# A decoder layer on 8 cores: S5's inputs loaded first, and the lag matrices computed ahead of chunk 0's norm

### Which function is being tuned?

```python
h = layer_norm(x, ln_in_g, ln_in_b)              # D = 1024, SEQ = 2048
z = h @ w_in                                     # 1536 columns: S5 | x_lru | gate
# S5: 32 groups x 16 channels, 64 complex states each
dt = exp(log_dt); mag = exp(dt * a_re)
abar = mag * (cos(dt * a_im) + i sin(dt * a_im))
q = (abar - 1) / a
bbar = q[..., None] * b
h_t = abar * h_{t-1} + bbar u_t
y = Re(c h) + d * u;  y = gelu(y);  y = y * sigmoid(y @ w_glu + b_glu)
# RG-LRU: conv of width 4, gates, h_t = a_t h_{t-1} + mult_t * (ig * xc), times gelu(gate)
y = [rms_norm(y_s5) ; rms_norm(y_lru)]
h = layer_norm(ALPHA * h + y @ w_mix_out)
h = layer_norm(ALPHA * h + CrossAttn(h, layer_norm(mem)))
h = layer_norm(ALPHA * h + square(relu(h @ w_ff1)) @ w_ff2)
```

### What does the change do?

Three things move. In SyncE's queue the load of xt (2 MB) goes behind csl, bsl and ident. GpSimd fills W4K with zeros first and then waits until csl and bsl have landed before it issues the first four cast loads and wab. On VectorE the lag matrices, with the small operations that lead to q, go ahead of the first seven steps of chunk 0's stage f, which hold its input norm.

```diff
@@ VectorE
         DVE.tensor_scalar(out=halves[:, 3, :], in0=halves[:, 3, :], scalar1=-4.0, scalar2=None, op0=ALU.mult).then_inc(S["su_cn"], 1)
 
-        gen = dve_f(0)
-        for _ in range(7):
-            next(gen)
-
         lm1, den, qre, qim = sm(), sm(), sm(), sm()
         ts(lm1, lr, -1.0, ALU.add)
...
             cmul(nr, ni, gr, gi, lr, li)
             gr, gi = nr, ni
         DVE.engine_nop().then_inc(S["su_G"], 1)
+
+        gen = dve_f(0)
+        for _ in range(7):
+            next(gen)
@@ GpSimd
+        POOL.memset(W4K[:], 0.0).then_inc(S["su_k0"], 1)
+
+        POOL.wait_ge(S["d_csl"], 16)
+        POOL.wait_ge(S["d_bsl"], 16)
         for n in range(4):
             first(n)
         fills["pool"] = 4
         POOL.dma_start(out=wab[:], in_=wab_d).then_inc(S["d_wab"], 16)
-        POOL.memset(W4K[:], 0.0).then_inc(S["su_k0"], 1)
@@ SyncE
         SP.dma_start(out=sl[:], in_=s5sl_d).then_inc(S["d_sl"], 16)
         SP.dma_start(out=vecs[:], in_=vecs_d).then_inc(S["d_vecs"], 16)
-        SP.dma_start(out=xt[:], in_=xT_v[:, :, 0:NT]).then_inc(S["d_xt"], 16)
         SP.dma_start(out=F0[:], in_=csl_d).then_inc(S["d_csl"], 16)
         SP.dma_start(out=bsl[:], in_=bsl_d).then_inc(S["d_bsl"], 16)
         SP.dma_start(out=ident[:], in_=ident_d).then_inc(S["d_ident"], 16)
+        SP.dma_start(out=xt[:], in_=xT_v[:, :, 0:NT]).then_inc(S["d_xt"], 16)
```

### What does the profiler show before the change?

How to read it: one execution, slowest core, us unless ns; L and a number is a source line. 1 busy time by engine, 2 the same in 40 slices (tenths; PEclk the granted TensorE clock), 3 DMA queues, 4 the chain that set the end, 5 groups by cost and what they waited for, 6 DMA issues and landing times.

```text
span 2280.4 us, 29088 instructions; the slowest of 8 cores (2263.9 to 2280.4 us)
## 1 busy us (share of the span) xinstructions
PE 1771.5 (78%) x9228; PEld 821.5 (36%) x9228; DVE 1391.0 (61%) x2141; ACT 1049.1 (46%) x1494; POOL 424.2 (19%) x532
## 2 busy tenths in 40 slices
PE   0450124658499998999899989998999899999895
PEld 0250101223144443443344434443443344444342
DVE  3961524147757775777577757775876488644623
ACT  2220033245546654665465546564556465534412
POOL 1560020022312112201220122013101310120100
PEclk9755556778799999999999999999999999999998
DMA  6948973998265546544664476446634663443451
GB/s 127 218 114 185 245 167 98 215 248 259 76 241 192 175 151 226 209 154 161 214 225 140 166 248 213 147 156 225 225 136 159 220 232 130 148 166 138 135 189 55
DMA packets 89763, 406.34 MB, mean 178 GB/s; under 512 B 23568, under 2 KB 23824, under 8 KB 53136
## 3 DMA queue, kind: packets, MB, share of 16 engines
q1 hardware_dynamic: 76960, 364.89, 47.0%
q0 software_dynamic: 12656, 39.60, 10.3%
HBM read 358.25 MB, written 68.16 MB: 187 GB/s over the span
## 4 chain that ended last, share of the span: by engine, by line
PE 62%; DMA 17%; DVE 8%; ACT 5%; issue 4%; POOL 3%; SPq 1%; DVEq 0%; ACTq 0%; POOLq 0%
PE bank L412 35%; PE bank L607 17%; DMA outT<-R 3%; DMA R<-sc_z 3%; PE bank L351 2%; DMA F<-csl 2%; DVE R L823 2%; ACT R L1158 2%; DMA ring<-w_ff1b 1%; DMA ring<-sc_b 1%; PE bank L347 1%; PE bank L447 1%; PE bank L546 1%; PE bank L582 1%; DMA bf_ff1a<-ring 1%
## 5 line engine op out<-in xcount | busy, mean ns | idle before, releaser
L412 PE MATMUL bank<-h2b,ring 128*128 128x512 bf16 x2048 | 461.4, 383 | 30.7 <-ACT rl L1369 30.7
L607 PE MATMUL bank<-ffb,ring 128*128 128x512 bf16 x2048 | 452.2, 379 | 3.6 <-DVE ffb L1058 3.6
L1496 POOL TENSOR_SCALAR R<-R,vecs 128x512 f32<-128x512 f32 x192 | 203.8, 1073 | 947.2 <-ACT h2b L1158 493.9
L412 PEld LDWEIGHTS bank<-h2b,ring 128*128 128x128 bf16 x2048 | 200.8, 99 | 280.0 <-issue 48.3
L1058 DVE TENSOR_TENSOR ffb<-rl 128x512 bf16<-128x512 f32 x256 | 173.2, 691 | 197.3 <-ACT rl L1369 197.2
L607 PEld LDWEIGHTS bank<-ffb,ring 128*128 128x128 bf16 x2048 | 198.7, 98 | 240.0 <-issue 4.5
L1369 ACT ACTIVATE rl<-bank 128x512 f32<-128x512 f32 x256 | 148.0, 592 | 178.5 <-PE bank L412 167.6
L412 PE MATMUL bank<-ba,ring 128*128 128x512 bf16 x1024 | 228.7, 383 | 0.9 <-ACT bb L1331 0.9
L412 PE MATMUL bank<-hb,ring 128*128 128x512 bf16 x768 | 174.4, 386 | 27.6 <-ACT hb L1158 25.3
L1015 DVE SCALAR_TENSOR_TENSOR R<-R,bank 128x512 f32<-128x512 f32 x128 | 86.5, 684 | 134.9 <-POOL R L1496 89.5
L1309 ACT ACTIVATE bb<-R 128x1024 bf16<-128x1024 f32 x64 | 67.4, 1054 | 192.0 <-DVE R L1015 191.7
(11 more groups left out here) (223 smaller groups left out, 2688.6 us busy)
## 6 DMA issues: line engine op xcount, KB each, us to landing
ring<-bf_ff1a SPq DMA_DIRECT2D x32, 1024.0 KB, 4.9
ring<-bf_ff2a SPq DMA_DIRECT2D x32, 1024.0 KB, 7.1
ring<-bf_ff1b SPq DMA_DIRECT2D x32, 1024.0 KB, 6.6
ring<-bf_ff2b SPq DMA_DIRECT2D x32, 1024.0 KB, 4.9
ring<-sc_c SPq DMA_DIRECT2D x32, 896.0 KB, 6.7
ring<-bf_in SPq DMA_DIRECT2D x21, 1024.0 KB, 7.7
xt<-xT SPq DMA_DIRECT2D x8, 2048.0 KB, 9.0
sc_z<-xt SPq DMA_DIRECT2D x8, 2048.0 KB, 11.4
```

What stands on the lines that cost most here:

```text
L412: ins = PE.matmul(b[:], w[:, m % 4, kt, :], rhs(kt), start=kt == 0, stop=kt == 7)
L607: ins = PE.matmul(b[:], w[:, m % 2, kt, :], ffb[:, kt, :], start=kt == 0, stop=kt == 15)
L1496: POOL.tensor_scalar(out=r[:, kt, :], in0=r[:, kt, :], scalar1=vc(gname, kt), scalar2=vc(bname, kt), op0=ALU.mult, op1=ALU.add).then_inc(S ...
```

### What were the times without the change?

| | |
|---|---|
| median of 3 runs | 2283.06 us (2279.29 to 2287.53) |
| profiled execution's own time | 2281.53 us |
| span of its slowest core (core 1) | 2280.4 us |
| spans of the eight cores | 2263.9 to 2280.4 us |
| busy TensorE / VectorE / ScalarE / GpSimd | 1771.5 / 1391.0 / 1049.1 / 424.2 us |
| share of TensorE in the chain that ended last | 62% |
| share of DMA in that chain | 17% |
| load of csl into F0, from issue to landing | 39.0 us |

### What did the forecast say?

The prediction took one serial chain in the opening 240 us to set the pace: norm 15.3 us later, less 3.5 beside the powers, 12 us at the tables, perhaps a sixth absorbed; 2293 us, range 2284 to 2301.

### Faster or slower?

The edit cost 0.52% of the run time.

The changed kernel takes 2294.93 us (median of 5 executions, 2290.32 to 2300.2); the ratio to the kernel before is 1.0052, with a 95% interval of 1.0027 to 1.0077. It is slower by about 12 us, and the prediction was 2293 us. In some executions of this program one die, or both, run at a lower granted clock and take longer; the ratios and medians here leave these out.

What follows compares the result with a forecast made beforehand.

Steps and rivals of the forecast that it cites:

- The chain: Opening 240 us: chunk 0's norm releases the input projection, then GpSimd's powers of lambda, which hold back ScalarE's evictions, RHO and tables.
- csl and bsl would land in time and that the later casts would cost nothing: Loads land while VectorE reduces angles, removing a 23.62 us wait; casts start some 8 us later at no cost.
- The norm 15.3 us later: Chunk 0's norm on VectorE: 3.8 us preparation plus 35.1 us lag matrices less the 23.6 us wait removed.
- The 35.1 us for eight lag matrices: VectorE ahead of the norm: eight lag matrices at 4.39 us each without contention.
- the 17.9 us: When VectorE's angle reduction was taken to end, 41.55 less 23.62, by which csl and bsl should have landed.
- 3.5 us given back beside the powers: GpSimd's five powers, 42.6 us before, 35.7 uncontended: half of the 6.9 us between was expected back.
- the half that I took it for: Share of the 6.9 us in GpSimd's powers put to contention, which goes; the other half, cast issues, stays.
- Nothing that ends last waits for the lag matrices: Setup: lag matrices ready far earlier gain nothing, since VectorE already waited 13.39 us for ScalarE's RHO.
- A sixth absorbed later: After the tables: perhaps a sixth of the 12 us delay is absorbed by later slack of the DMA stream.
- the sign: Whole kernel slower, by 0.4%; slower by over 0.3% had a chance of 0.65.

### Why was the prediction right?

**The main cause.** The changed kernel is slower because the eight lag matrices and their preparation, 38.9 us of VectorE's time that used to be off the chain, now run ahead of chunk 0's norm, and the norm sets the prologue. The new order of loads gives back less than that. The two halves, run alone, show it: with the loads, the casts' wait and the early fill changed but VectorE in its old order, the kernel took 0.9933 (0.991 to 0.9955) of its time before, 15 us less; with only VectorE's order changed it took 1.015 (1.013 to 1.017), 34 us more. Both together, the changed kernel, gave 1.0052, 12 us more. That is less than the 19 us to which the halves add up, because with both some of VectorE's early work fits into a wait for xt that the other order leaves empty (last point of this section). With half of the lag matrices left out, the changed kernel fell to 0.9993 of the kernel before, 13 us less than whole; the same cut in the kernel before made no difference that can be told (0.9993, 0.998 to 1.0006).

Medians of the eight cores, in us. "First Zs" is VectorE's first write into Zs, the last step of S5's setup, behind the powers and the tables; "k projection" is the first matmul of the memory's k projection; the last column is the median span of the cores in the profiled execution:

| kernel | norm starts | powers start | first Zs | k projection starts | span |
|---|---|---|---|---|---|
| before | 42.7 | 89.0 | 175.9 | 377.3 | 2273.2 |
| loads, casts and fill only | 28.0 | 74.2 | 161.6 | 362.2 | 2258.9 |
| VectorE's order only | 81.3 | 127.3 | 210.2 | 410.2 | 2305.3 |
| changed | 55.6 | 102.3 | 186.4 | 387.7 | 2286.2 |
| before, half the lag matrices | 42.0 | 88.5 | 172.1 | 372.1 | 2268.7 |
| changed, half the lag matrices | 43.9 | 90.4 | 174.8 | 374.8 | 2270.0 |
| changed, fill behind the casts | 60.3 | 106.6 | 190.9 | 391.2 | 2285.1 |

**The chain: right, but for a stretch beside the powers.** I argued that the norm releases the projection, the projection GpSimd's powers, and these all the rest. In the seven kernels the norm starts between 28.0 and 81.3 us, and the powers start 46.0 to 46.7 us after it in each. What I overlooked: on five of the eight cores of the changed kernel (one of eight before) the chain passes the first three powers by and runs over the cast of w_mix and the write-back of its ring tile. GpSimd issues that cast behind the projection's matmuls too (96.95 us against 83.81 before, on the cores shown), so the norm's delay is carried on this way as well.

**That csl and bsl would land in time and that the later casts would cost nothing: right.** csl landed 5.2 us after its issue instead of 39.0, and VectorE took it up at 14.5 us without idling. With the loads, casts and fill as changed and VectorE's order restored, the powers started 14.8 us earlier than before, for a norm 14.7 us earlier.

**The norm 15.3 us later: the size was off, it was 12.9** (55.6 against 42.7). The 35.1 us for eight lag matrices were right: 4.38 us each. The step that was wrong took over from the kernel before the 17.9 us at which VectorE had reduced the angles of abar, its first work. Its first copy had taken 4.76 us there, under GpSimd's fill of W4K; the change also moves that fill to the front, the copy took 1.23 us, and the angles were done at 14.5, 3.4 us sooner. The prediction gave the moved fill no price. The norm came 2.4 us sooner than forecast and not 3.4, because the core that I read had waited for csl 0.8 us longer than the median core (norm at 43.5 against 42.7), which had made my 15.3 too small. With the fill alone put back behind the casts another VectorE operation was held, for 6.16 us, and the norm started at 60.3. The Trainium skill ("SBUF — State Buffer", section "Who interferes with whom") says that copies and tensor_scalar on VectorE can take a port pair that GpSimd shares, and that whoever holds it blocks the other for a whole instruction. The traces agree with that: the held copy (4.76 us) and tensor_scalar (6.16 us) ended within 0.05 us of the fill. The tensor_scalar had started 0.85 us ahead of the fill, though, while GpSimd issued a DMA, so what held it in that first part isn't shown. Two tensor_tensor beside the fill took 0.45 us together in the changed kernel, as they do without it.

**3.5 us given back beside the powers: about right, 2.8.** From the first power to the first Zs it took 86.9 us before and 84.1 in the changed kernel. The five powers took 42.65 us before. Without the lag matrices beside them they took 39.5 us on three of the cores, a gain of 3.1; on the five whose chain runs over bf_mix, where the cast ahead of the fourth power waits for that write-back (2.18 us on the core shown), 40.0 to 42.5. In the kernel before one core of eight had that wait, and in the kernel with the loads alone none. On the cores shown the write-back landed at about 115 us before, while the third power ended at 116.2; in the changed kernel it landed at 128.1 and the third power had ended at 126.5. So the contention that went is about the half that I took it for, and on the five cores another wait took part of it back.

**Nothing that ends last waits for the lag matrices: right.** VectorE's wait for RHO, ScalarE's result ahead of the tables, grew from 13.39 to 75.91 us. With only VectorE's order changed, the lag matrices were ready some 30 us earlier than before, and the kernel took 34 us longer.

**A sixth absorbed later: not seen.** I took 2 of 12 us off for slack of the DMA stream, with no row to show it. The first Zs is 10.5 us late, the k projection 10.4, the spans 13.0 and the ratio says 12. The two misses, a norm 2.4 us earlier than I put it and no absorption, cancelled: 2293 was predicted, 2294.9 measured. So part of that closeness is luck; the sign and the main terms are not. What adds the last 2 us behind 400 us isn't resolved: the spans of the cores of one kernel differ by 12 to 21 us, and the kernel with the fill behind the casts, 4.5 us later at the first Zs than the changed kernel, had in its one execution a median span 1 us shorter.

**Why the good half didn't save the other.** With the loads alone VectorE waits 11.3 us for xt (16.7 to 28.0). Of 38.9 us put ahead of the norm only these are free, so the order costs 27.6 us against a gain of 14.7: 12.9 together, which is what the norm shows. With the loads as they were, none of it was free: VectorE waited for csl ahead of this work, and behind it xt had long landed, so the norm came 38.6 us later.

### What carries over to other kernels?

An idle stretch that ends with a load isn't room for any amount of work: once the load comes earlier, what may go ahead of the critical step is only what still fits before the next arrival, here 11.3 us until xt. Ask of every block that is moved up who waited for its result before; if its consumer already waited for something else (13.39 us for RHO here), being early buys nothing. A change that carries a gain and a loss should be timed by halves; here the halves were 0.9933 and 1.015.

### What did the runs show of the hardware?

- A fill on GpSimd of 128x6144 bf16 (5.2 us) held a VectorE copy and a tensor_scalar of 16 columns until it ended: 4.76 and 6.16 us instead of 0.18. The second had started at 12.39 us, 0.85 us ahead of the fill but under GpSimd's DMA issue of 12.20, so not all of its length is the fill's. Where such a fill stood in the program decided what it cost: VectorE's angles ended at 17.9, 14.5 and 19.3 us in the three kernels.
- tensor_tensor on both engines slow each other: of VectorE's operations of 128x512 f32 beside the powers most took 1.35 to 1.58 us, and two 2.6 to 2.7 (on the core shown), instead of 0.69; GpSimd's adds took 1.53 us beside the lag matrices instead of 1.26, and with half the lag matrices left out 1.30.
- A load of 512 KB landed after 5.2 us when issued ahead of the 2 MB load and of the casts, and after 39.0 when issued in the same queue behind the one and beside the others.
